# The high weights of the values' units moved by 128 bytes, and their wide stream read low part first

## What was changed

In the values' units alone the high parts of the weights are written 32 elements (128 bytes) lower in their slot, and the wide stream takes the low part first, then the high part. The two halves of an output in PSUM thereby hold the terms in the other order; their sum is taken as before. To make room, all parts in `hl` lie 512 bytes higher and `hl` is 512 bytes longer. Where a unit with the high parts at the usual place follows, two units later, one with the lower place (`behind_v`), its first half overlaps the other's second half by 32 elements, so `hi` waits for that second half too.

```diff
+def is_v(kind, n):
+    return n in {"1": range(12, 18), "A": (), "B": (4, 5), "C": (4, 5)}[kind]
...
-HI_AT, LO_AT, SLOT, HL = 16, UC + 32, 2 * UC + 128, 4 * UC + 224
+HI_AT, LO_AT, SLOT, HL = 144, UC + 160, 2 * UC + 128, 4 * UC + 352
+V_SHIFT = 32
...
-        def part(j, e, h, a=0, n=UC // 2):
-
-            first = j % 2 * SLOT + (LO_AT if e else HI_AT) + h * UC // 2 + a
+        def part(j, e, h, a=0, n=UC // 2, v=False):
+
+            first = j % 2 * SLOT + (LO_AT if e else HI_AT - V_SHIFT * v) + h * UC // 2 + a
             return hl[:, first:first + n]
...
                 for k in range(UC // n):
                     h, a = k * n // (UC // 2), k * n % (UC // 2)
-                    first = j % 2 * SLOT + HI_AT
-                    pair = hl[:, first:first + 2 * (LO_AT - HI_AT)].rearrange("p (e n) -> p e n", e=2)
-                    views.append(pair[:, :, h * UC // 2 + a:h * UC // 2 + a + n])
+                    first, apart = j % 2 * SLOT + HI_AT - V_SHIFT, LO_AT - HI_AT + V_SHIFT
+                    pair = hl[:, first:first + 2 * apart].rearrange("p (e n) -> p e n", e=2)
+                    views.append(pair[:, ::-1, h * UC // 2 + a:h * UC // 2 + a + n])
                 return views
...
-            def hi(u0, j, halves=(0, 1), n=UC // 2):
+            def hi(u0, j, halves=(0, 1), n=UC // 2, v=False, behind_v=False):
 
                 landed = 8 * u0 + 16 * (j // 2 + 1)
                 for h in halves:
                     if not (isinstance(u0, int) and u0 + j < 2):
-                        act.wait_ge(half_done, 2 * (u0 + j) + h - 3)
+                        act.wait_ge(half_done, 2 * (u0 + j) + (1 if behind_v else h) - 3)
                     act.wait_ge(raw_landed[j % 2][h], landed)
                     a = h * UC // 2
-                    nc.scalar.activation(part(j, 0, h, 0, n), raw[:, bass.ds(j % 2 * UC + a, n)], ACT.Copy)\
+                    nc.scalar.activation(part(j, 0, h, 0, n, v), raw[:, bass.ds(j % 2 * UC + a, n)], ACT.Copy)\
                         .then_inc(hi_done, 1)
...
-                        hi(u, n + 2, halves)
+                        hi(u, n + 2, halves, v=is_v(kind, n + 2), behind_v=is_v(kind, n) and not is_v(kind, n + 2))
...
-                        lo(u, n + 2, halves)
+                        lo(u, n + 2, halves, v=is_v(kind, n + 2))
```

More of the change, by code:

```diff
@@ L536, in mm, with split_view @@
                 return nc.tensor.matmul(out, lhsT, rhs, start=start, stop=stop, skip_group_check=True)
-            def split_view(j, n):
-                return [[part(j, e, k * n // (UC // 2), k * n % (UC // 2), n) for k in range(UC // n)] for e in range(2)]
+            def split_view(j, n, v=False):
+                return [[part(j, e, k * n // (UC // 2), k * n % (UC // 2), n, v) for k in range(UC // n)] for e in range(2)]
             def in_order(ks, subs, side, wide, narrow):
@@ L616, in unit @@
                     base, first, last = 0, True, True
-                wh, wl = split_view(j, CH)
+                wh, wl = split_view(j, CH, form == "t")
                 if form == "r":
@@ L856, in pair @@
                         cc = n // 2
-                        is_v = (kind == "1" and 6 <= cc < 9) or (kind in "BC" and cc == 2)
-                        unit(u + n, n, c + cc, cc, h3, n % 2 == 0, n % 2 == 1, "t" if is_v else "f", halves=halves,
+                        unit(u + n, n, c + cc, cc, h3, n % 2 == 0, n % 2 == 1, "t" if is_v(kind, n) else "f", halves=halves,
                              side=SIDE[kind].get(n, ()))
@@ L1149, in pair @@
                         if kind in "BC" and j == 3 and what == "u":
-                            hi(u, 5, (0,))
+                            hi(u, 5, (0,), v=True)
                             act.wait_ge(evac_done, c + 2 + 2)
@@ L1275, in _, with lo @@
             tt, stt = nc.vector.tensor_tensor, nc.vector.scalar_tensor_tensor
-            def lo(u0, j, halves=(0, 1), n=UC // 2):
+            def lo(u0, j, halves=(0, 1), n=UC // 2, v=False):
                 for h in halves:
@@ L1281, in lo @@
                     a = h * UC // 2
-                    tt(part(j, 1, h, 0, n), raw[:, bass.ds(j % 2 * UC + a, n)], part(j, 0, h, 0, n).bitcast(F32),
+                    tt(part(j, 1, h, 0, n), raw[:, bass.ds(j % 2 * UC + a, n)], part(j, 0, h, 0, n, v).bitcast(F32),
                        ALU.subtract).then_inc(lo_done, 1)
@@ L1639, in pair @@
                         if kind in "BC" and j == 3 and what == "u":
-                            lo(u, 5, (0,))
+                            lo(u, 5, (0,), v=True)
                             dve.wait_ge(sq_hi, pi - 4 * l - 8 + 1)
```

## What the kernel has to compute

```python
# first block
proj = jnp.einsum('bsd,de->bse', h, w_in[layer])          # 2048 x (2*2048 + 3*3072 + 1024 + 2*2048)
rnn_x, rnn_gate, q, k, v, attn_gate, g_rnn, g_attn = split_columns(proj)
...
y = jnp.einsum('bsd,de->bse', merged, w_o[layer])

# second block, two layers
u = h @ w_in
(a_cq, a_ckv, a_kr, a_z, b_q, b_k, b_v, b_z,
 c_q, c_k, c_v, c_z, gate_logits) = jnp.split(u, SPLIT_POINTS, axis=-1)
...
y = gates[:, :, 0] * (branches[0] @ w_branch[0])
...
return y @ w_out
```

## Where the time went without the edit

| | |
|---|---|
| median of 3 runs | 3114.3 us (3113.28 to 3114.61) |
| the profiled execution's own time | 3115.12 us |
| its span in the trace | 3113.2 us |
| TensorE matmuls busy | 3090.9 us (99%), 18230 instructions |
| TensorE weight loads busy | 2727.4 us (88%) |
| VectorE busy | 2128.1 us (68%) |
| ScalarE busy | 1732.4 us (56%) |
| DMA | 571.73 MB, 184 GB/s mean |
| mean granted TensorE clock | 0.998 |

### One profiled run, no edit

The page is one execution under the profiler, slowest core; times in us unless marked ns, Lnnn a source line. Parts: engine busy times, 40 slices in busy tenths (PEclk is TensorE's granted clock), DMA queues, the critical chain, the costliest instruction groups (busy, mean ns, idle before and its releaser), DMA issues.

```text
span 3113.2 us, 52092 instructions
## 1 busy us (share of the span) xinstructions
PE 3090.9 (99%) x18230; PEld 2727.4 (88%) x18230; DVE 2128.1 (68%) x2741; ACT 1732.4 (56%) x2291; POOL 0.2 (0%) x4
## 2 busy tenths in 40 slices
PE   8999999999999999999999999999999999999999
PEld 7888888888888788988888888888898888888888
DVE  7677576666667687766766655777776676665675
ACT  5685444444445556655655555645665656555563
POOL 0000000000000000000000000000000000000000
PEclk9999999999999999999999999999999999999999
DMA  7656655555656555565556666566556555666655
GB/s 227 196 176 199 205 190 164 187 176 175 188 165 215 181 167 167 159 198 179 175 175 194 184 183 188 180 201 190 164 159 202 174 177 173 194 189 184 182 185 180
DMA packets 569813, 571.73 MB, mean 184 GB/s; under 512 B 26352, under 2 KB 565488, under 8 KB 569712
## 3 DMA queue, kind: packets, MB, share of 16 engines
q1 hardware_dynamic: 569712, 570.42, 59.3%
HBM read 568.25 MB, written 2.10 MB: 183 GB/s over the span
## 4 chain that ended last, share of the span: by engine, by line
PE 95%; DVE 2%; ACT 2%; issue 1%; DMA 0%; SPq 0%; DVEq 0%; ACTq 0%
PE pg L536 89%; PE pa L777 1%; PE pa L794 1%; PE pa L784 1%; PE pa L536 1%; DVE hl L1282 1%; PE pa L753 1%; ACT hl L939 1%; PE pa L795 1%; PE pa L710 0%; DMA raw<-w_in 0%; PE pa L885 0%; DMA raw<-w_o 0%; SPq L455 0%; DVE mix L1817 0%
## 5 line engine op out<-in xcount | busy, mean ns | idle before, releaser
L536 PE MATMUL pg<-hT,hl 128*128 128x512 f32 x11456 | 1995.8, 334 | 1.5 <-DVE hl L1282 1.5
L536 PEld LDWEIGHTS pg<-hT,hl 128*128 128x128 f32 x11456 | 1730.3, 188 | 232.4 <-DVE hl L1282 6.1
L1282 DVE TENSOR_TENSOR hl<-raw,hl 128x1024 fp32r<-128x1024 f32 (+1 forms) x1071 | 1254.6, 1209 | 299.7 <-ACT hl L939 291.7
L939 ACT ACTIVATE hl<-raw 128x1024 fp32r<-128x1024 f32 (+1 forms) x1071 | 1084.8, 1045 | 295.9 <-PE pg L536 274.5
L536 PE MATMUL pg<-uT,hl 128*128 128x256 f32 (+1 forms) x3712 | 630.3, 331 | 16.4 <-DVE uT L1363 7.6
L536 PEld LDWEIGHTS pg<-uT,hl 128*128 128x128 f32 x3712 | 554.5, 190 | 87.6 <-issue 15.7
L947 ACT ACTIVATE corr<-pg 128x512 f32<-128x512 f32 x286 | 170.0, 594 | 817.4 <-PE pg L536 817.4
L536 PE MATMUL pg<-hl,hT 128*128 128x512 f32 (+1 forms) x1792 | 318.5, 336 | 0.0
L536 PEld LDWEIGHTS pg<-hl,hT 128*128 128x128 f32 x1792 | 274.5, 188 | 38.6
L1289 DVE TENSOR_TENSOR work<-pg,corr 128x512 f32<-128x512 f32 (+1 forms) x154 | 105.7, 686 | 292.2 <-ACT corr L947 291.9
L1114 ACT ACTIVATE work<-work,sm 128x256 f32<-128x256 f32 (+3 forms) x144 | 69.3, 482 | 131.2 <-DVE sm L1560 129.2
(11 more groups left out here) (191 smaller groups left out, 1368.5 us busy)
## 6 DMA issues: line engine op xcount, KB each, us to landing
raw<-w_in SPq DMA_DIRECT2D x791, 512.0 KB, 4.7
raw<-w_br SPq DMA_DIRECT2D x96, 512.0 KB, 4.4
raw<-w_out SPq DMA_DIRECT2D x64, 512.0 KB, 4.7
raw<-w_rnn SPq DMA_DIRECT2D x32, 512.0 KB, 4.9
raw<-w_o SPq DMA_DIRECT2D x32, 512.0 KB, 5.1
raw<-w_att SPq DMA_DIRECT2D x16, 512.0 KB, 4.1
raw<-w_uq SPq DMA_DIRECT2D x16, 384.0 KB, 4.0
tab<-tabs SPq DMA_DIRECT2D x5, 896.0 KB, 7.1
```

The source lines that it names most:

```text
L536: return nc.tensor.matmul(out, lhsT, rhs, start=start, stop=stop, skip_group_check=True)
L939: nc.scalar.activation(part(j, 0, h, 0, n), raw[:, bass.ds(j % 2 * UC + a, n)], ACT.Copy)\
L1282: tt(part(j, 1, h, 0, n), raw[:, bass.ds(j % 2 * UC + a, n)], part(j, 0, h, 0, n).bitcast(F32), ALU.subtract).then_inc(lo_done, 1)
```

## Forecast, written ahead of the run

The prediction took TensorE as the bound, with 95% of the chain that ended last. From 3114.3 us it took 4.3 us for the values' units and added nothing for the wait: 3110.0 us, range 3103 to 3116 us.

## Measured

The kernel needs nearly the same time, 0.23% more.

The change makes the kernel slower: 3121.18 us (3120.14 to 3121.98, 12 runs) against 3114.0 us (3113.24 to 3114.89, 12 runs) of the kernel before beside it, 7.2 us more. The ratio is 1.0023, with a 95% interval of 1.0015 to 1.003.

The account below looks back on a forecast made before the run.

Parts of the forecast that it names:

- the added wait costs nothing: ScalarE's longer wait in 20 head pairs: about 1 us later, fits in 3.41 us idle, adds nothing to the end.
- the change can act only through the distance between the matmuls of the values' units: On TensorE these matmuls never idled for an operand, so only their spacing counts; at most 6.4 us to win.
- about two thirds of the surplus of the values' chunks over the others would be won: 28 values' chunks on TensorE, each 0.23 us longer, 6.4 us in all; 4.3 us of it would be won.
- a backward jump doubles the surplus: Values' wide stream: jumping backward costs more than forward, adding 6.4 us, so 3120.7 us; chance under one in ten.
- placing all other parts 512 bytes higher is neutral: Other units keep their distance of high to low parts, only 512 bytes higher; expected to cost no time.

## Afterwards

### Why the prediction was wrong

The main cause of the 7.2 us is that ScalarE waits longer before it overwrites the weights of a values' unit, which in the eight head pairs of kind B, one of the model's four kinds of attention, delays the softmax until TensorE stalls. With that wait alone put into the kernel before, it took 3119.95 us against 3113.75 us. With the changed kernel's wait cut down to the 32 columns that really overlap, it took 3115.2 us against the same 3113.75 us. With the wait in all places but those of kind B, the kernel before took 3113.42 us against 3113.76 us.

- **That the added wait costs nothing: this step failed.** The prediction read it from one pair of kind C, where ScalarE stood idle for 3.41 us before its next copy out of PSUM, and took that for slack. The delay of about 1 us was sized rightly for kinds B and C (1.03 us in the trace after); in kind 1 there was none. But the next thing behind the wait in ScalarE's order was not that copy. It was the norm of queries and keys, the head of a chain: norm, rotation, scores, softmax, transposes. In kind C VectorE stood idle for 2.59 us behind the norm, which took up the delay, and its probabilities were done 5.70 us before TensorE's transposes. In kind B VectorE has a rotation in that place and no idle time, so the delay went down the whole chain, whose end stood only 0.35 us ahead of TensorE (probabilities done at 1419.09 us, second transposes at 1419.44 us). Of the 1 us, 0.30 us was taken up there and 0.71 us came out as a stall: 8 x 0.71 = 5.7 us, against 6.2 us measured for the wait alone.
- **That the change can act only through the distance between the matmuls of the values' units: this step failed with it.** TensorE did set the end of the kernel before, with 95% of the chain that ended last. But most of the loss came where TensorE had never waited before, at the transposes of the attention probabilities, so the table of its waits before had no line for them. Slack does not appear in a table of waits. It had to be read as the distance between the end of the producer and the start of the consumer.
- **That about two thirds of the surplus of the values' chunks over the others would be won (4.3 us): this step failed too.** Such a chunk takes 11.10 us and the others 10.88 us, so the surplus is there. But with the order of the two parts alone changed, or their places alone, the chunks took 11.09 us, and with both 11.15 to 11.17 us. So neither this direction nor this distance of the jump sets the surplus, and even without the long wait the changed kernel gains nothing (3115.2 us against 3113.75 us). What the surplus does consist of stays open, as no run takes the moving operand from one piece.
- **That the time could end slower because a backward jump doubles the surplus (3120.7 us): the figure came within 0.5 us of the measured 3121.18 us by luck, as the mechanism did not hold.** With the order alone the kernel took 3113.24 us against 3113.75 us. Order and places together cost 1.3 us in the traces, over 28 chunks; the kernel without the long wait, 1.45 us above the kernel before, agrees, but its interval also holds zero, so this part rests on the chunks in the traces. Why only the two together cost it was not found.
- **That placing all other parts 512 bytes higher is neutral: right.** The other units' chunks take 10.88 us in every trace.

The two parts, 5.7 and 1.3 us, make 7.0 us of the 7.2 us.

On the price of cutting a copy in two: the whole half takes 1.05 us, the pieces of 992 and 32 columns 1.02 and 0.23 us, and the chain behind began only 0.13 us later. The Trainium skill, "ScalarE: Activation LUTs", section "What ACT_TABLE_LOAD costs", gives an activation with immediate scale and bias as 186 ns and 0.833 ns a column, with about 93 ns of overlap between neighbours. By that, as an estimate, the pieces would take 1.01 and 0.21 us, and the trace agrees within 0.02 us.

### What to carry to other kernels

Before calling an added wait free, follow the engine's own program order behind it to the first instruction that starts a dependent chain, and measure that chain's slack where it meets the busy engine; do so in every kind of stage that has the wait, since here 1 us cost 0.7 us in each pair of one kind and nothing in another, and in a third the wait caused no delay at all. If a wait guards a small overlap, split the write so that only the overlapping columns wait: with 32 of the 1024 columns waiting instead of all, the stall was gone from all eight pairs, and the kernel stood 1.45 us above the kernel before instead of 7.2 us. A stage that no table of waits mentions may be 0.35 us from a stall.

### What the runs showed of the hardware

A chunk of the values (32 pairs of a wide and a narrow matmul, 16 a unit), whose wide stream comes in two pieces of 256 columns, took 11.10 us with the high part first at the old places. With the low part first, or with the new places (high parts 128 bytes lower, everything 512 bytes higher), it took 11.09 us, and with both together 11.15 to 11.17 us, in the changed kernel and in the one with the short wait. The chunks of kinds B and C show the same pattern: 12.05 us at first, 12.01 and 12.03 us with one thing changed, 12.09 us with both. So in these traces the speed of the matmul stream depended on places and order jointly: about 0.06 us in 32 pairs, 2 ns a pair, were lost with both, where either alone lost nothing and gained a little. One trace of each kernel shows this, with the same length in all chunks of a sort to 0.01 us; the cause stays open.
